# A mixture-of-experts layer on one core: an expert's tokens spread over its 64 slots in a strided order

### What is the reference?

```python
g_idx = jnp.argmax(g_logit, axis=-1)                       # one of 4 groups
top_p, top_i = lax.top_k(jax.nn.softmax(e_logit, axis=-1), TOP_E)   # 2 of the group's 8 experts
...
expert_id = g_idx[:, None] * E_PER_GROUP + top_i
...
hid = jax.nn.silu(jnp.einsum('nd,edf->nef', hb, w_exp_gate)) * jnp.einsum('nd,edf->nef', hb, w_exp_up)
return jnp.einsum('nef,efd->nd', hid * combine[..., None].astype(hid.dtype), w_exp_down)
```

### What was edited?

Only the table of the slots' ranks differs. Before, slot c of an expert takes the token of rank c. After, slot 32b + 4j + a takes the one of rank 8b + j + 16a (b is 0 or 1, j 0 to 7, a 0 to 3). The same tokens go to the same expert; the lists, the gathers, the scatters and the matmuls keep their number and shape, and the same count of slots stays empty.

```diff
-            g.iota(iota_r, [[1, CAP]], base=0, channel_multiplier=0, **f32)
+            g.iota(iota_r.rearrange("p (b j a) -> p b j a", j=8, a=4), [[8, CAP // 32], [1, 8], [16, 4]], base=0,
+                   channel_multiplier=0, **f32)
```

### What does the profiler show before the change?

One profiled execution on the slowest core, in us unless ns is written; L12 is line 12 of the kernel. 1 busy time (PEld: TensorE's weight loads), 2 busy tenths in 40 slices (PEclk: granted clock), 3 DMA queues, 4 the chain that ended last, 5 costly groups with the idle time before them and its releaser, 6 DMA issues.

```text
span 1592.0 us, 16891 instructions
## 1 busy us (share of the span) xinstructions
PE 1462.5 (92%) x6490; PEld 856.1 (54%) x6490; DVE 621.1 (39%) x1682; ACT 329.7 (21%) x792; POOL 112.8 (7%) x172
## 2 busy tenths in 40 slices
PE   5999999999899999988999999999999987997772
PEld 3554555445467754456577544566565454554441
DVE  2205489404664441454445344234454153111113
ACT  3214310212210101134200011244410141221210
POOL 6000000102100000001000100100000001111100
PEclk9999999899899999999999999999999997999997
DMA  7241121110332425416123340112022947999996
GB/s 215 81 135 27 41 53 40 54 53 1 113 99 66 159 106 180 137 54 229 49 66 100 138 133 6 43 50 84 23 70 90 372 163 312 420 420 420 421 417 253
DMA packets 129776, 234.63 MB, mean 147 GB/s; under 512 B 13536, under 2 KB 91360, under 8 KB 114720
## 3 DMA queue, kind: packets, MB, share of 16 engines
q1 hardware_dynamic: 116864, 186.70, 32.8%
q0 software_dynamic: 12832, 46.84, 8.1%
HBM read 215.79 MB, written 24.02 MB: 151 GB/s over the span
## 4 chain that ended last, share of the span: by engine, by line
PE 79%; DMA 11%; DVE 5%; SPq 2%; ACT 1%; issue 1%; POOL 0%; POOLq 0%; DVEq 0%; ACTq 0%
PE ps L776 19%; PE ps L668 16%; PE ps L795 7%; PE ps L1230 4%; PE ps L633 3%; PE ps L724 3%; PE ps L1296 3%; DMA arena<-in_w_exp_gate 2%; DMA bulk<-in_w_exp_down 2%; DMA bulk<-in_w_exp_gate 2%; DMA arena<-in_w_exp_up 2%; PE ps L796 2%; SPq L580 2%; PE ps L818 1%; PE ps L1319 1%
## 5 line engine op out<-in xcount | busy, mean ns | idle before, releaser
L776 PE MATMUL ps<-bulk 128*128 128x512 f32 x688 | 303.4, 597 | 3.1 <-DVE mix L2013 1.6
L776 PEld LDWEIGHTS ps<-bulk 128*128 128x128 f32 x688 | 129.5, 192 | 157.6 <-issue 153.5
L668 PE MATMUL ps<-arena 128*128 128x320 f32 x496 | 138.2, 433 | 0.1
L795 PE MATMUL ps<-bulk 128*128 128x512 f32 x256 | 135.1, 609 | 0.0
L668 PEld LDWEIGHTS ps<-arena 128*128 128x128 f32 x496 | 94.2, 190 | 39.7 <-DVE arena L1983 0.6
L1296 PE MATMUL ps<-bulk,arena 128*64 128x256 f32 x624 | 86.6, 390 | 16.1 <-DMA bulk<-in_w_exp_up 5.5
L668 PE MATMUL ps<-arena,bulk 128*128 128x320 f32 x312 | 88.5, 432 | 0.0
L796 PEld LDWEIGHTS ps<-bulk 128*128 128x128 f32 x256 | 48.6, 190 | 61.2 <-issue 61.2
L1296 PEld LDWEIGHTS ps<-bulk,arena 128*64 128x64 f32 x624 | 55.5, 141 | 43.7 <-issue 24.9
L1230 PE MATMUL ps<-bulk 128*128 128x512 f32 x160 | 70.6, 595 | 2.6 <-issue 2.6
L668 PEld LDWEIGHTS ps<-arena,bulk 128*128 128x128 f32 x312 | 59.3, 190 | 24.7
(11 more groups left out here) (418 smaller groups left out, 2053.5 us busy)
## 6 DMA issues: line engine op xcount, KB each, us to landing
bulk<-in_w_in SPq DMA_DIRECT2D x48, 512.0 KB, 4.0
bulk<-in_w_exp_down SPq DMA_DIRECT2D x22, 1024.0 KB, 15.5
bulk<-in_w_exp_gate SPq DMA_DIRECT2D x20, 1024.0 KB, 29.6
bulk<-in_w_exp_up SPq DMA_DIRECT2D x19, 1024.0 KB, 26.3
bulk<-in_w_in SPq DMA_DIRECT2D x7, 2048.0 KB, 14.1
arena<-in_w_exp_up SPq DMA_DIRECT2D x13, 1024.0 KB, 29.8
arena<-in_w_exp_gate SPq DMA_DIRECT2D x12, 1024.0 KB, 21.5
arena<-in_w_exp_down SPq DMA_DIRECT2D x10, 1024.0 KB, 30.4
```

What stands on the lines that cost most here:

```text
L668: return [mm(dst, w[:, k, :], x[:, k, :], start=k == 0, stop=k == KH - 1) for k in range(KH)]
L776: last = mm(ps[4 + n % 2][:, :], lhs[:, k, tok:tok + P], ring[f % 2][:, k, :], start=k == 0, stop=k == KD - 1)
L795: mm(ps[b][:, 0:TP], tw[s][:, k, :], hT[:, k, 0:TP], start=k == 0, stop=k == KD - 1)
```

### What were the times without the change?

| | |
|---|---|
| time, median of 3 runs | 1602.91 us (1601.41 to 1605.19) |
| profiled execution: time, span | 1593.8 us, 1592.0 us |
| TensorE busy | 1462.5 us (92% of the span) |
| VectorE, ScalarE, GpSimd busy | 621.1, 329.7, 112.8 us |
| chain that ended last, by engine | PE 79%, DMA 11%, DVE 5%, SyncE's issues 2% |
| indirect gathers, to landing | 16, median 10.7 us |
| indirect scatters, to landing | 16, median 8.4 us |
| DMA share of 40 slices | 7241121110332425416123340112022947999996 |

### What was expected?

The prediction took the 16 DMA engines to set the pace, with a backlog on about a quarter of them at the end. Matrix 7 to 9 us earlier less 1, transfers 0.5: 1602.9 - 7.5 = 1595.4 us, range 1591.5 to 1600.5.

### What happened to the run time?

Change in run time: -0.36%.

The change made the kernel faster, by little but clearly:

| | before | after |
|---|---|---|
| time, median of 13 runs | 1600.98 us (1597.70 to 1605.86) | 1594.23 us (1588.65 to 1598.35) |
| ratio, 95% interval | | 0.9964 [0.9949, 0.9979] |
| profiled execution: time, span | 1593.8 us, 1592.0 us | 1597.56 us, 1595.8 us |

A forecast was written before the change was run, and what follows sets the result against it.

The forecast's parts named there:

- the unevenness that stays: At the end of the weight stream, engines still unequal after the change: 1 us taken off the gain.
- the two transfers on the chain: First gather (5.62 us) and last scatter (3.23 us), both on the chain, get shorter by perhaps 0.5 us together.
- the saturated stretch: From 1350 to 1550 us, DMA share 1.01 to 1.02 at 420 GB/s: same bytes, so the change can't shorten it.
- the last expert matrix lands 7 to 9 us earlier: Landing at 1561.0 us before: near 5 us from idle share, 2 to 4 us from `x_rows`, less 1 us.
- the 2 MB of `x_rows`: Loads behind the last weights, 5 us at 420 GB/s: with equal engines they land after them, giving 2 to 4 us.
- the lagging engines are slow by themselves, not by their rows: In the end drain, the spread order gains nothing or adds a few rows: 1603 to 1606 us; no separate chance given.

### Why was the prediction right: a backlog on a few DMA engines?

The prediction was 1595.4 us, within 1591.5 to 1600.5 us and faster with a chance of 0.86; the measured time is 1594.23 us. The mechanism held: a few engines had a backlog of gathered and scattered rows, and spreading the rows shortened the drain. Two terms of its sum were off, the unevenness that stays (1 us forecast, an estimated 3.8 us found) and the two transfers on the chain (0.5 us forecast, 0.3 us found).

**The main cause.** In the experts' stage the 16 DMA engines are saturated, mean share 1.01 to 1.02 at 420 GB/s from 1350 to 1550 us before. The weights fill all partitions alike; the gathers and scatters, which skip empty slots, don't. Rows are counted here as if each engine served four neighbouring slots and the four 32 further on. With each expert's tokens in its first slots, the ranks from 32 up (an expert has 40 rows on average) then fall on the same few engines, pair after pair. By this count three of the 16 have 110 to 116 rows, which fits the share of 0.28, then 0.20, from 1557 to 1563 us. Those engines have a backlog at the end, and the last expert matrix waits for their part of it. The change's order deals these ranks over all. Three runs show it. With only the upper 32 slots of each expert reordered the kernel took 1594.94 us, ratio 0.9957 [0.9942, 0.9973], the full gain. With only the lower 32 reordered it took 1599.99 us, ratio 0.9995 [0.9977, 1.0012], no measurable gain. With a stride of eight, which loads half of the engines with nearly all rows, it took 1608.23 us, ratio 1.0043 [1.0028, 1.0058], slower than the original.

| fullest engine, rows over all pairs (mean 80) | order of the slots | ratio to before |
|---|---|---|
| 87 | the change | 0.9964 |
| 87 | upper half alone | 0.9957 |
| 116 | the kernel before | 1 |
| 116 | lower half alone | 0.9995 |
| 128 | stride of eight | 1.0043 |

The rows are the routing of the reference's inputs, counted by groups of four slots; the ratios follow that count, not how many slots were moved. The traces name no engine, so the rows per engine are counted and not seen. Whether the limit is the engine itself, or something behind it that serves the same slots, these runs don't tell apart, nor how much of the gain comes from the gathers and how much from the scatters.

The Trainium skill, page "DMA: Bandwidth & Descriptors", section "The descriptor swizzle", states the map for a 128-partition transfer: engine = 8 * (partition >> 6) + ((partition >> 2) & 7). The runs agree with it, and for indirect transfers too: under the stride of eight the share stood at 0.50 to 0.55 for 15 us, as many engines as hold 125 to 128 rows by the map.

**The forecast that the saturated stretch can't get shorter, only what follows it: right.** From 1500 to 1550 us the share is 1.01 before and after, at 420 and 421 GB/s. What went is the drain: 0.97 to 0.10 over some 15 us before, full until 1563 us and gone 5 us later after.

**The forecast that the last expert matrix lands 7 to 9 us earlier, less 1 us for unevenness that stays: mis-sized.** It landed 4.6 us earlier, 235.2 us after the first gather instead of 239.8 us. The term that failed is the 1 us. An estimate of what stays: if all engines had ended together, the queue would have been empty at about 1566.0 us (1563 plus 0.78, 0.15 and 0.05 of 3 us each), and the 5 us of `x_rows` behind the weights put the matrix at 1561 us. It came at 1564.8 us, so 3.8 us of unevenness stay. The fullest engine still has 7 rows more than the mean, each both gathered and scattered; 7 x 2 x 4 KB at 26 GB/s (a sixteenth of 420) make 2.2 us of these. By the same sum before: the queue would have been empty at 1556.7 us (1548 plus 0.97, 0.88, 0.46, 0.28, 0.20 and 0.10 of 3 us each), the matrix in at 1551.7, it came at 1561.0, 9.3 us late, for 36 rows over the mean (11.2 us). The count of rows is thus 1.9 us too high before and 1.6 us too low after, so it is an estimate and no more. By it the unevenness fell by 5.5 us, and about 1 us was lost at the start of the stage: 30 us after the first gather the kernel after had moved 7.85 MB, the kernel before 8.26 MB.

**The forecast that the 2 MB of `x_rows`, which stand behind the last weights, would land after them: borne out.** After, their last piece lands at 1569.7 us, 4.9 us behind the last expert matrix.

**The rival that the lagging engines are slow by themselves, not by their rows: ruled out as the main cause.** It forecast that another order would win nothing. The orders moved the time by 0.43% up and 0.43% down, each the way that the rows of the fullest engine did. A small difference between the engines themselves would not show in these runs.

**The forecast that the first gather and the last scatter, both on the chain, lose perhaps 0.5 us: half as much.** The last scatter went from 3.23 to 2.96 us; it took 2.95 us with the upper half reordered alone, and 3.22 and 3.26 us in the two orders that brought no gain. The first gather did not get shorter (5.62 to 5.69 us).

**The total.** 7.5 us were forecast, the medians give 6.75 us, the ratio 5.8 us and the profiled pair 4.6 us, all inside the interval of 3.4 to 8.2 us. So the closeness of the total says little about its terms. Part of it is luck: the forecast was taken off a median of 3 runs, 1602.9 us, and the median of 13 is 1600.98 us. Below full clock the last 16 matmuls took 5.33 and 5.37 us instead of 3.7 us in the two orders without gain; whether the kernel before often loses these 1.7 us as well, which would widen the gain, was not tried.

### What carries over to other kernels?

Where the DMA engines are saturated, look at how the share falls at the end of the stream, not only at its height: a share that steps down to a quarter or a half over 10 us or more can mean that a few engines hold the rest. The area above it is then the most that an even deal can give: here an estimated 9.3 us, of which the profiled pair shows 4.6 us. For indirect transfers with skipped rows, deal the rows by groups of four partitions (and the same group 32 further on), and count the rows of the fullest engine for a proposed order before running it: here 116, 87 and 128 told the sign of each outcome. Spreading empty slots by a stride that divides the partitions another way can be worse than packing them.

### What did the runs show of the hardware?

A skipped row costs a packet, but next to no bytes. The queue of GpSimd in the last 112 us of the trace before, with its six scatters and two gathers (packets, MB, share):

```profile
q0 software_dynamic: 1152, 2.58, 5.9%
```

Eight indirect transfers make 144 packets each, which is 128 slots and 16 more, while 2.58 MB are about 79 rows of 4 KB each, the filled ones. So the count of packets is the same whatever the order (12832 on this queue in both kernels and in the three others) and hides the unevenness; only bytes per engine, or the shape of the drain, show it.

Waiting at the end may have a second price. With only the lower half reordered, and with the stride of eight, both with a long drain, the last 16 matmuls took 5.33 and 5.37 us instead of 3.7 us, in windows with a granted clock of 0.71 and 0.72, and of 0.81 and 0.62, between full speed (2.4 GHz) and half of it. They came after short stretches of work with waits between them (TensorE 1.69 of 3 us busy in one, 1.64 of 3 us in the other). In the trace before they ran at 1.00 after a drain as long, so it does not come every time. Nor does it come only in a long drain: after the change the clock was 0.75 from 1545 to 1548 us, and with the upper half reordered alone 0.50 from 1545 to 1550 us, both while the DMA share stood at 1.02. What ties the clock to the drain is thus not shown.
